# Out projection between the heads, decays made by TensorE, low halves on GpSimd: one edit bundle in a chain of layers

### What does this kernel compute?

```python
def _ssd_mixer(u, ...):                          # first block, layer 0
    z, xbc, dt_raw = split(u @ w_in)             # 2048, 3072 and 32 columns
    xbc = silu(causal_conv4(xbc) + b)            # x (2048), B and C (4 groups of 128 each)
    dt = softplus(dt_raw + dt_bias); a = -exp(a_log)
    a_cs = cumsum(dt * a)                        # per head
    decay[t, s] = exp(a_cs[t] - a_cs[s])  where s <= t, else 0
    y[h] = (C_g B_g^T * decay[h]) @ (x[h] * dt[h]) + x[h] * d_skip[h]     # 32 heads of 64
    hg = y * silu(z); hg = rmsnorm_of_each_group(hg) * gate_g             # 4 groups of 8 heads
    return hg @ w_out                            # 2048 -> 1024
def _conv_ffn(u):                                # both layers of the first block
    h = causal_conv3(u @ w_up) + b; g, val = split(h)
    return (silu(g) * val) @ w_down
def gated_deltanet(h):                           # second block, layer 1, 8 heads of 128
    qkv = silu(causal_conv4(h @ w_qkv))
    # per chunk: (I + L) X = rhs with L strictly lower triangular
    sol = triangular_solve(I + L, rhs)
```

### What does the change do?

1. The z slabs are written out one by one on PE. The step sizes stand between them: softplus in four parts on DVE behind z slabs 3, 4, 5 and 6, the ten transposes behind slab 9, the first two broadcasts behind slab 12.
2. The decays: PE broadcasts the cumulative sums in two parts (`a_hi` and `a_lo`, rounded and rest) and adds a mask of 0 and -1e30 by a third product; ACT applies Exp straight from PSUM with a bias, nine instructions per head. DVE's `log_decay` and the causal multiply go.
3. ssd_out is cut into four quarters of its inner dimension, one per group. It is 32 half-slab tiles, of which 18 stand between heads 14 to 31 and 14 behind them. y has one bank pair (banks 2 and 3) in place of two; one slot (banks 0 and 1) serves the out tiles, C B^T, the x transposes and the group sums, now at fixed heads of each group.
4. POOL makes the low halves in bc, xs, up0 of both feed-forward layers, dn_qk and dn_v. DVE keeps the others.
5. In the deltanet inverse the product for the untransposed inverse goes. PE transposes the updated transposed one after DVE's subtraction, and DVE copies it.

```diff
-STAGES = [("dt", 1, 1), ("bc", 8, 1), ("xs", 16, 1), ("z", 16, 1), ("ssd_out", 8, 2)]
+STAGES = [("dt", 1, 1), ("bc", 8, 1), ("xs", 16, 1), ("z", 16, 1)] + [(f"ssd_out{r}", 8, 4) for r in range(4)]
...
+        def lows_begin(eng, name):
+
+            eng.wait_ge(S("w_lo"), SLAB0[name] + AHEAD)
+
+        def lows_pool(pool, name):
+            lows_begin(pool, name)
+            steps(pool, name, lambda j, i: slab_lo(pool, SLAB0[name] + j, i))
...
+                if r == 0:
+                    lows_begin(dve, f"ffn{layer}_down0")
...
-                slab_lo(dve, SLAB0[name] + j, i)
...
+        Y_BANK = 2
+        CB_STEP = [((0, 0, 0, 0, 512), (0, 1, 0, 512, 16), (3, 1, 16, 384, 144), (4, 1, 160, 512, 16), (2, 1, 176, 256, 272)),
+                   ((1, 0, 0, 128, 400),)]
+        XT_STEP = [(0, 1), (2, 3), (4,)]
+        GROUP_STEP = {1: ("cb", 0), 3: ("cb", 1), 4: ("xt", 0), 5: ("xt", 1), 6: ("xt", 2)}
+        FIRST_OUT = 14
...
+            def z_slab(j):
+                pe.wait_ge(S("w_lo"), Z0 + j + 1)
+                pe.wait_ge(S("tile_taken"), Z_T + j + 1)
+                blocks_pe(pe, Z0 + j, 2 * ((Z_T + j) % 2), xh, xl, 0, KT, 0, True, True).then_inc(S("slab_done"), 1)
...
+                for k, a in enumerate((a_hi, a_lo)):
+                    pe.matmul(ps[:, b0, 0:OFF], pick, a[R32, P:LA], start=k == 0, stop=k == 1, skip_group_check=True)
+                    pe.matmul(ps[:, b0 + 1, 0:SEQ], pick, a[R32, 0:SEQ], start=k == 0, stop=False, skip_group_check=True)
+                    pe.matmul(ps[:, b0, OFF:OFF + META], pick, a[R32, SEQ:LA], start=False, stop=False, skip_group_check=True)
+                pe.matmul(ps[:, b0 + 1, :].rearrange("p (a t) -> p a t", a=4), sel_r[:],
+                          later_r[:].rearrange("p (a t) -> p a t", a=1).to_broadcast((P, 4, P)),
+                          start=False, stop=True, skip_group_check=True)
+                mm = pe.matmul(ps[:, b0, OFF:OFF + META], sel_r[:], later_r[:, 0:META], start=False, stop=True,
+                               skip_group_check=True)
                 mm.then_inc(S("ssd_bc"), 1)
...
-                yb = 4 if p % 2 == 0 else 2
-                if hh % 2 == 0 and p >= 2:
-                    pe.wait_ge(S("ssd_y_taken"), p - 1)
-                if e == 4 and hh > HPG:
-                    pe.wait_ge(S("ssd_gln"), hh // HPG)
+                p, po, e, g = hh // 2, 64 * (hh % 2), hh % HPG, hh // HPG
+                if hh % 2 == 0 and p:
+                    pe.wait_ge(S("ssd_y_taken"), p)
...
+            def out_tile(w):
+                r, u = w // KT, w % KT
+                if u == 0:
+                    pe.wait_ge(S("hg_lo"), 4 * r + 4)
+                if u % 2 == 0:
+                    pe.wait_ge(S("w_lo"), OUT_S + w // 2 + 1)
+                mm = blocks_pe(pe, OUT_S + w // 2, out_at(w), hg_hi, hg_lo, 4 * (u % 2), 4 * (u % 2) + 4, 4 * r, True, True)
+                mm.then_inc(S("slab_done") if u % 2 else S("ssd_even"), 1)
+
+            for j in range(XT):
+                z_slab(j)
+                if j == 9:
+                    rows_to_tokens()
+                if j == 12:
+                    bcast(0)
+                    bcast(1)
...
+            pe.wait_ge(S("ssd_xt_taken"), 1)
+            x_transposes(0, 2, 0)
+            pe.wait_ge(S("ssd_xt_taken"), 2)
+
+            slot_taken = (S("ssd_xt_taken"), 3)
...
-                elif hh + 2 < SSM_HEADS:
+                if hh + 2 < SSM_HEADS:
                     bcast(hh + 2)
-                if e == 3 and g:
-                    group_sum(g - 1)
+                if hh >= FIRST_OUT:
+                    pe.wait_ge(*slot_taken)
+                    out_tile(hh - FIRST_OUT)
...
-                act.wait_ge(S("ssd_min"), hh + 1)
-                d, b0 = dec[:, hh % 3, :], 6 * (1 - hh % 2)
-                for i, bk, c, t, m in ((0, 0, 128, 128, 128), (0, 1, 0, 256, 272), (1, 1, 0, 256, 272)):
-                    act.activation(d[:, packed(i, t):packed(i, t) + m], ps[:, b0 + bk, c:c + m], ACT.Exp,
+                act.wait_ge(S("ssd_bc"), hh + 1)
+                if hh >= 3:
+                    act.wait_ge(S("ssd_y"), hh - 2)
+                d, b0 = dec[:, hh % 3, :], bc_bank(hh)
+                for i in range(4):
+                    act.activation(d[:, LOFF[i]:LOFF[i] + P], ps[:, b0 + 1, P * i:P * i + P], ACT.Exp,
                                    bias=a_neg[:, i, hh:hh + 1])
-                for v in (d[:, 0:P], d[:, LOFF[1]:LOFF[1] + P], d[:, LOFF[2]:LOFF[4]]):
-                    act.activation(v, v, ACT.Exp)
-                act.activation(d[0:META, LOFF[4]:LPK], d[0:META, LOFF[4]:LPK], ACT.Exp).then_inc(S("ssd_exp"), 1)
-
-            def group_factor(g):
+                    act.activation(d[:, LOFF[i] + P:LOFF[i + 1]], ps[:, b0, P * i:OFF], ACT.Exp,
...
+            act.preload_act_table_set("natural_log_exp_and_others")
...
-            def log_decay(hh):
-
-                dve.wait_ge(S("ssd_bc"), hh + 1)
-                if hh >= 3:
-                    dve.wait_ge(S("ssd_y"), hh - 2)
-                for i, (s0, n, nl) in enumerate(LBLK):
-                    bk, m = (0 if i < 2 else 1), (P if i < 2 else nl)
-                    c = s0 - 256 * bk
-                    op = dve.tensor_scalar(dec[0:n, hh % 3, LOFF[i]:LOFF[i] + m], ps[0:n, 6 * (1 - hh % 2) + bk, c:c + m],
-                                           a_tok[0:n, i, hh:hh + 1], 0.0, ALU.subtract, ALU.min)
...
+            def add_out(w):
+                if w % 2:
+                    dve.wait_ge(S("slab_done"), OUT_S + w // 2 + 1)
+                else:
+                    dve.wait_ge(S("ssd_even"), w // 2 + 1)
+                b, u = out_at(w), w % KT
+                dve.tensor_tensor(cut(h[:, u, :], LA), ps[:, b:b + 2, 0:264], cut(h[:, u, :], LA),
+                                  ALU.add).then_inc(S("tile_taken"), 1)
...
+            lows_begin(dve, "z")
+            for j in range(XT):
+                slab_lo(dve, Z0 + j)
+                take_scaled(dve, "z", j, 0, z_t[:, j, :], LA)
+                if j in (3, 4, 5):
+                    step_size(*((1, 4), (5, 5), (6, 9))[j - 3])
+                if j == 6:
+                    decay_rows()
+                if j == 10:
+                    tokens()
+            take_cb(0, 0, 0)
+            take_cb(0, 1, 2)
+            take_x(0, 0, 0)
+            take_x(0, 1, 2)
...
+                if hh >= FIRST_OUT:
+                    if hh % 2 == 0:
+                        slab_lo(dve, OUT_S + (hh - FIRST_OUT) // 2)
+                    add_out(hh - FIRST_OUT)
...
             stats_pool(pool, 0, LA)
+            lows_pool(pool, "bc")
+            lows_pool(pool, "xs")
...
-                        if k < 6:
-                            for c in range(CH):
-                                mm = pe.matmul(ps[:, b0 + 2, P * c:P * c + P], w[XTM][:, c, :], w[DM][:, c, :],
-                                               start=True, stop=True)
                         mm.then_inc(S("dn_px"), 1)
+                    for z, hh, b0, w in both if k < 6 else ():
+                        pe.wait_ge(S("dn_xt"), 14 * pr + 2 * k + z + 1)
+                        for c in range(CH):
+                            mm = pe.transpose(ps[:, b0 + 2, P * c:P * c + P], w[XTM][:, c, :], ident[:])
+                        mm.then_inc(S("dn_pt"), 1)
...
-                        for t, bk in ((XTM, 1), (XM, 2))[:2 if k < 6 else 1]:
-                            v = w[t][:].rearrange("p a b -> p (a b)")
-                            dve.tensor_tensor(v, v, ps[:, b0 + bk, :], ALU.subtract).then_inc(S("dn_x"), 1)
+                        v = w[XTM][:].rearrange("p a b -> p (a b)")
+                        dve.tensor_tensor(v, v, ps[:, b0 + 1, :], ALU.subtract).then_inc(S("dn_xt"), 1)
+                    for z, hh, b0, w in both if k < 6 else ():
+                        dve.wait_ge(S("dn_pt"), 10 * pr + 2 * (k - 1) + z + 1)
+                        dve.tensor_copy(w[XM][:].rearrange("p a b -> p (a b)"), ps[:, b0 + 2, :]).then_inc(S("dn_xm"), 1)
...
         def dn_pool(pool):
-
+            lows_pool(pool, "dn_qk")
+            lows_begin(pool, "dn_v")
+            for j in range(2):
+                slab_lo(pool, SLAB0["dn_v"] + j)
...
             def pool(e):
+                lows_pool(e, f"ffn{layer}_up0")
```

More of the change, by code:

```diff
@@ new lines, in ssd_pe @@
+                if e in GROUP_STEP and g + 1 < GROUPS:
+                    kind, k = GROUP_STEP[e]
+                    pe.wait_ge(*slot_taken)
+                    if kind == "cb":
+                        cb_products(g + 1, k, 0)
+                        slot_taken = (S("ssd_cb_taken"), 2 * (g + 1) + k + 1)
+                    else:
+                        x_transposes(g + 1, k, 0)
+                        slot_taken = (S("ssd_xt_taken"), 3 * (g + 1) + k + 1)
+            for w in range(SSM_HEADS - FIRST_OUT, 4 * KT):
+                if w == SSM_HEADS - FIRST_OUT:
+                    pe.wait_ge(S("ssd_y_taken"), SSM_HEADS // 2)
```

(42 more changed lines are left out.)

356 lines of the change are left out of this document (181 added, 175 removed).

### Where does the old version spend its time?

How to read it: one execution, slowest core, us unless ns; L and a number is a source line. 1 busy time by engine, 2 the same in 40 slices (tenths; PEclk the granted TensorE clock), 3 DMA queues, 4 the chain that set the end, 5 groups by cost and what they waited for, 6 DMA issues and landing times.

```text
span 3416.9 us, 49420 instructions
## 1 busy us (share of the span) xinstructions
PE 3166.4 (93%) x19200; PEld 2720.1 (80%) x19200; DVE 1954.3 (57%) x2940; ACT 1014.2 (30%) x1634; POOL 447.1 (13%) x542
## 2 busy tenths in 40 slices
PE   6997879999999999999996999999999878899998
PEld 6996559999998777989995667788876677778886
DVE  5745883647574434656566555444567666664444
ACT  3223342322233444322222333222232522132221
POOL 2000222000020332200014002000100122220002
PEclk9998989999999999999998999999999999999999
DMA  3221002222222000222221222222222100022222
GB/s 116 81 85 37 1 5 88 80 80 88 91 93 68 32 32 31 81 75 92 87 91 65 72 71 71 89 96 93 98 81 80 56 1 1 1 80 92 99 93 80
DMA packets 64344, 235.13 MB, mean 69 GB/s; under 512 B 7248, under 2 KB 7248, under 8 KB 63952
## 3 DMA queue, kind: packets, MB, share of 16 engines
q1 hardware_dynamic: 62928, 229.05, 19.9%
q0 software_dynamic: 1280, 4.20, 0.4%
HBM read 231.12 MB, written 2.10 MB: 68 GB/s over the span
## 4 chain that ended last, share of the span: by engine, by line
PE 57%; DVE 14%; issue 6%; ACT 5%; POOL 2%; DVEq 1%; ACTq 0%; POOLq 0%
PE ps L268 36%; PE ps L297 8%; DVE conv_acc L322 5%; ACT w_high L230 3%; DVE conv_acc L319 1%; PE ps L1027 1%; PE ps L1048 1%; PE ps L1016 1%; PE ps L1358 1%; PE ps L1705 1%; PE ps L1386 1%; POOL sqa L377 1%; PE ps L1700 1%; PE ps L1034 1%; DVE t L436 1%
## 5 line engine op out<-in xcount | busy, mean ns | idle before, releaser
L268 PE MATMUL ps<-x_hi,w_high 128*128 128x264 f32 (+1 forms) x2968 | 768.4, 319 | 68.8 <-DVE w_low L235 33.1
L268 PE MATMUL ps<-x_lo,w_high 128*128 128x264 f32 (+1 forms) x2968 | 759.1, 316 | 0.0
L268 PE MATMUL ps<-x_hi,w_low 128*128 128x264 f32 (+1 forms) x2968 | 756.6, 315 | 0.0
L235 DVE TENSOR_TENSOR w_low<-w_raw,w_high 128x1024 fp32r<-128x1024 f32 x426 | 550.9, 1294 | 260.1 <-ACT w_high L230 258.8
L268 PEld LDWEIGHTS ps<-x_hi,w_high 128*128 128x128 f32 x2968 | 490.9, 190 | 124.3 <-issue 55.1
L230 ACT ACTIVATE w_high<-w_raw 128x1024 fp32r<-128x1024 f32 x426 | 446.1, 1050 | 440.9 <-DMA w_raw<-in_slabs 429.6
L268 PEld LDWEIGHTS ps<-x_lo,w_high 128*128 128x128 f32 x2968 | 490.2, 190 | 35.4 <-issue 2.2
L268 PEld LDWEIGHTS ps<-x_hi,w_low 128*128 128x128 f32 x2968 | 490.0, 190 | 34.1
L268 PE MATMUL ps<-mid_hi,w_high 128*128 128x264 f32 (+1 forms) x1280 | 373.9, 337 | 21.6 <-DVE mid_lo L421 19.9
L268 PE MATMUL ps<-mid_lo,w_high 128*128 128x264 f32 (+1 forms) x1280 | 374.0, 337 | 0.0
L268 PE MATMUL ps<-mid_hi,w_low 128*128 128x264 f32 (+1 forms) x1280 | 372.6, 336 | 0.0
(11 more groups left out here) (345 smaller groups left out, 4274.7 us busy)
## 6 DMA issues: line engine op xcount, KB each, us to landing
w_raw<-in_slabs SPq DMA_DIRECT2D x426, 512.0 KB, 3.6
rel_bias<-in_rel POOLq DMA_DIRECT2D x16, 256.0 KB, 2.9
h<-in_x SPq DMA_DIRECT2D x1, 2112.0 KB, 8.6
out_y<-h SPq DMA_DIRECT2D x8, 256.0 KB, 2.1
consts<-in_consts SPq DMA_DIRECT2D x1, 1032.0 KB, 13.3
par<-in_params SPq DMA_DIRECT2D x1, 346.5 KB, 9.0
```

Of the source, the lines that this page charges most:

```text
L235: dve.tensor_tensor(w_low[:, n % RING, :], w_raw[:, n % RING, :], w_high[:, n % RING, :].bitcast(F32), ALU.subtract).then_inc(S("w_lo"), 1)
L268: mm = pe.matmul(ps[:, 2 * tslot + k, 0:n], w, a[:, kb, c:c + n], start=first, stop=fin)
```

### How fast was the old version?

| what | value |
|---|---|
| median of 3 runs | 3413.55 us (3411.88 to 3416.43) |
| the profiled execution | 3418.59 us, span 3416.9 us |
| PE busy | 3166.4 us, 93%, granted clock 0.97 in the mean |
| DVE, ACT, POOL busy | 57%, 30%, 13% |
| read from HBM | 231.12 MB, 68 GB/s over the span |
| chain that ended last | PE 57%, DVE 14%, issue 6%, ACT 5% of the span |

### What happened to the run time?

The kernel now needs 2.3% less time.

The changed kernel takes 3334.41 us in the median of four runs (3330.09 to 3338.47), the kernel before 3414.99 (3411.88 to 3416.52): a ratio of 0.9765, 95% interval 0.9748 to 0.9782, 80.6 us less. The forecast was 3337 and faster. The profiled execution took 3333.84 us with a span of 3332.1.

A forecast was written before the change was run, and what follows sets the result against it. PE, busy 93%, was taken as the bound. Gains of 21 + 15 + 29 + 12 = 77 us off 3418.6 gave 3341.6, less 5 for the median 3337; range for 8 in 10: 3295 to 3390.

The forecast's parts named there:

- Step sizes, 21: Between last z tile and first y: 35.3 us falls to 10, z grows by 4; gain 21 us.
- Heads and out projection, 15: Heads with out projection merged in: 263.4 us against 278.5, of which 242.7 is PE's own work; gain 15 us.
- the division of 31.4 us by 32: Heads: PE's idle time taken as 0.98 us per head, kept in 14 heads without a tile, none in 18 others.
- Tap stages, 29: POOL's low halves: bc and xs gain 6 us, two up0 layers 14, deltanet projections 9; together 29.
- The bound by periods: bc and xs: 157.4 us less 25 slabs at PE's 5.87 us, a gain of at most 10.6 us.
- PE's idle time of 5.25: bc and xs: PE idle for 5.25 us before the change; the gain of 6 us was taken near it.
- The cost of POOL to DVE: Tap stages: DVE loses 0.6 of POOL's 2.4 us low half, 1.5 us, making its loop 5.3 us a slab.
- Inverse, 12: Deltanet inverse: twenty levels of two heads, each from 6.18 to about 5.6 us; gain 12 us.
- The block: Rival, tap stages: POOL's 2.4 us block DVE wholly, 6.2 us per slab; total gain 61, time 3353; chance 0.17.
- Heads stall: Rival, heads: every wait for the shared slot and single y bank pair shows; loss of 15, time 3367; chance 0.11.
- slower: Rival, tap stages: POOL's low half costs 4.66 us and blocks DVE throughout, 8.46 us a slab; time 3534; chance 0.06.
- cold transposes: Rival, inverse: transposes let PE's clock drop, 20 levels lose 56 us in place of gaining 12; time 3405; chance 0.02.

The follow-up runs named there:

- the two late-order kernels: Low halves on DVE behind their tile's taps: on the kernel before, 3363.32 us; on the changed kernel, in place of POOL's low halves, 3313.50 us.

### Why was the prediction right?

The total came out within 3 us of the median, and each term kept its sign. Point by point:

- **Step sizes, 21.** Right: 24.8 less 4.5. The rest of the gap measured 10.5 us, with PE busy for 7.29.
- **Heads and out projection, 15.** Measured 17.6, by two errors that nearly cancel, which is luck. PE's own work is 253.2 us (180.88 + 72.33) where 242.7 was taken: a broadcast takes 1.51 to 1.61 us instead of 1.4, 4 to 7 us over 32 heads, and a tile between heads 3.09 instead of 2.93, 3 us over 18. Against that, PE pauses for 7.7 us of the 260.9 where 20.7 were kept (13.7 for the 14 heads without a tile and 7 for the slow clock and the first y): the step that failed is the division of 31.4 us by 32. The view of waits shows 16 waits, nine of them on late weights, the chain from which the change removes DVE's step. And the tiles between heads hide 7 us, not 18, as the run without them shows. The clock came back too: 0.91 and 0.96 over heads and out projection before, 0.98 and 1.00 now. By an estimate from these rows PE spent 40 us at the lower level before and 7 now, which is worth up to 16 us if its work takes twice as long there; no run separates this from the pauses.
- **Tap stages, 29.** Measured 11.0 + 11.2 + 12.1 = 34.3, or 32.7 with the 10.5 of the forecast's own deltanet window. The bound by periods was the better one for bc and xs: 10.6 forecast as the most, 11.0 measured. PE's idle time of 5.25, to which the term leaned, is too small a bound: PE's busy rows in that window sum to 152.15 us, where 25 slabs at 5.87 are 146.8. The cost of POOL to DVE was mis-sized, 1.5 against 1.9 us, and mis-read as a ratio. What the term left out is that DVE's wait for the high half could be taken away without POOL; the two late-order kernels show it.
- **Inverse, 12.** 8.5 between the landmarks, 11.9 in the run with the former inverse. A level fell to 5.34 us, below the 5.6 forecast. But the 20 levels were too many: the first one of each pair of heads got longer by 0.9 to 1.7 us. Its transposes wait there for DVE (the 3.92 us shown above), which is still at the pair's preparations. Why the two figures differ by 3.4 us, though the levels last 6.17 to 6.18 in both kernels with the former inverse, stays open.
- **The rivals.** The block is there and costs 1.9 us a slab, but does not decide the total. Heads stall (8.2 us of listed waits in all), slower (a low half costs DVE 1.9 us, not 4.66) and cold transposes (a level of 5.34 us at a granted clock of 1.00) did not come.

### What carries over to other kernels?

An engine's loop time in a profile is work plus waits in order; before moving work to another engine, look whether another place in the same queue takes the wait away. A group of equal instructions of which some take 0.77 and some 2.68 us was blocked here, not slow: read minimum and maximum of a group, not only its mean. Idle time summed over a stage is to be counted as single waits before it is divided among iterations.

### What did the runs show of the hardware?

POOL's subtraction of 128 x 1024 takes 2.44 us here against DVE's 1.23, and blocks one DVE tap with two SBUF inputs for 1.9 us (2.68 instead of 0.77). Four transposes of 128 x 128 in float32 take 0.66 us with PE's granted clock at 1.00. DVE's reciprocal of 32 x 528 takes 3.44 us where a tensor_scalar of that shape takes 0.41 to 0.48.
